# Weight slabs of a hybrid decoder layer moved as two DMAs of half their columns, each with its own semaphore

## The chip, the cores and the metric

One Trainium2 chip; the kernel runs on 8 of its cores at once, as one program with eight sets of inputs. No core talks to another. The metric is device time in microseconds of the slowest core, the median over runs. Each core has the engines TensorE (PE, with its weight loads as PEld), VectorE (DVE), ScalarE (ACT), GpSimd (POOL) and SyncE (SP), and 16 DMA engines.

## What is computed

One inference step of one trunk layer, in float32, for a prompt of 512 tokens and 8 single-token samples with 4096 cached positions each. D is 2048, the input projection has 5120 columns, the MLP 8192.

```python
z = rmsnorm(h, g_mix) @ w_in                       # q | k | v | u | v_g
o = rmsnorm(attend(q, k, v, lam), g_sub) * (1.0 - lam_init)   # differential attention, ALiBi
u, gv = jax.nn.gelu(z_u), rmsnorm(jax.nn.gelu(z_g), g_v)
sg = chunk_gate(u, gv, w_s, b_s)                   # u * (tril(W_s) v_g + b) per group
h = h + jnp.concatenate([attn_out, sg], axis=-1) @ w_out
h = h + jnp.square(jax.nn.relu(rmsnorm(h, g_ffn) @ w_up)) @ w_down
gate = jax.nn.sigmoid(rmsnorm(h, g_ple) @ w_ple_gate)
h = h + (p_i.astype(h.dtype) @ w_ple_proj) * gate
y = rmsnorm(h, g_final)
```

The outputs are y, and the new keys, values and gating rows.

## The kernel before

**Who does what.** Each core owns 64 prompt tokens and one sample (TO = 65 columns). It computes all keys of the prompt for itself, reads the cache pages of its own sample, and passes all weights of the layer through its own SBUF. The weights come in 204 slabs of 128 partitions x 2048 float32 (1 MB, 8 KB a row), each one contiguous block in DRAM. The function `slab_source` says which block slab s is.

**Slots.** Slabs 0 to 43 (40 of the input projection `w_in`, 4 of the prompt's raw inputs `x_keys`) go round three slots, `weight_slot0` to `2`. The 160 slabs of `wide` (from `OUT0` = 44 on; output projection 16, MLP up 64, MLP down 64, gate 16) go round five, since two more fit once earlier tensors are dead: `weight_slot_keys` and `weight_slot_sums`. `previous_holder(s)` is the slab that had the slot before. Each slot has one semaphore `slab_in`, raised by 16 with each landing, and `landed(s)` is the value it has when slab s is there.

**The order of the work** is written out by hand, one program for each engine; they meet in semaphores. SP issues every slab in the order of use (`slab`, from L433 on; the issue is L443), after a wait for the slot's last reader. Other transfers stand between: four parts of `x_rest` at the start, the 2 MB of `wp` ahead of slab 43, and seven small ones (inputs and outputs) behind slab 48.

**Three kinds of slab.** In a unit (`unit`, matmuls at L598) TensorE takes the slab as it is: 16 matmuls of 128x129; `group_done` frees the slot. Of a key slab (K0 to K0+7) and of a wide slab, ScalarE first writes a rounded copy `w_hi` and VectorE the remainder `w_lo`, in two pieces of 128x1024 a slab (half the columns each); TensorE multiplies the pieces. For the keys these are `split_key_hi` (L909) and `split_key_lo` (L1192) and the matmuls L614; for the wide part `split_hi` (L1029), `split_lo` (L1461) and `wide_piece` (L834), 6 matmuls of 128x512 a piece. `w_hi` and `w_lo` are rings of three pieces (W_RING), so ScalarE waits with piece m for the matmuls of piece m-3 (`w_used`). The pieces of the x_keys slabs are not split; they feed `sum_inputs` (L653).

**The cache pages** come by GpSimd's indirect DMAs (L515), 128 rows of 4 KB each, 32 for keys and 32 for values, in rings of three. Key pages are scored by VectorE beside the key units. Value pages are split by ScalarE (L986) and VectorE (L1350) in the same rings `w_hi`, `w_lo` and weighed by TensorE (L673) between the sums over x_keys and the value units.

**Ends of the wide part.** A column group (8 pieces, in MLP down 32) ends in PSUM; VectorE adds it to `res`, or ScalarE takes the relu or the sigmoid (L1099) from it, and its result is transposed back by TensorE a few pieces later.

Of the kernel before, what the change touches and what calls it, by code (L numbers as in the profile page):

```python
# [86 lines left out]
def slot_of(slab):  # L87
    return slab % SLOTS_FIRST if slab < OUT0 else SECOND_ORDER[(slab - OUT0) % SLOTS]
# [16 lines left out]
E_GV = E_K + H  # L105
# [109 lines left out]
def build_layer(nc, t_in, t_out):  # L215
    with ExitStack() as ctx:
        def sem(name):
            return ctx.enter_context(nc.semaphore(name))
# [130 lines left out]
        proj = (acc[:, 1, :], acc[:, 3, :], ps_n, ps_o)  # L349


        slab_in = [sem(f"slab_in{s}") for s in range(SLOTS)]
        group_done = sem("group_done")
        chunk_in = [sem(f"chunk_in{s}") for s in range(2)]
        gains_in, const_in = sem("gains_in"), sem("const_in")
# [74 lines left out]
        @block.sync  # L430
        def _(sp):
            def slab(s):
                held = previous_holder(s)  # L433
                if held >= OUT0:

                    sp.wait_ge(wlo_done, V_PIECES + PIECES_PER_SLAB * (held - OUT0 + 1))
                elif held >= 0:

                    sp.wait_ge(group_done, last_group(held) + 1)
                elif s >= OUT0:  # L440

                    sp.wait_ge(group_done, {SLOT_KEYS: E_GV, SLOT_SUMS: GROUPS}[slot_of(s)])
                sp.dma_start(slot[slot_of(s)][:, :], slab_source(s)).then_inc(slab_in[slot_of(s)], 16)  # L443

            for i in range(2):
                sp.dma_start(x_chunk[:, half(i), :], t_in["x_chunk"][:, half(i), :]).then_inc(chunk_in[i], 16)
            sp.dma_start(gains[:, :], t_in["gains"]).then_inc(gains_in, 16)
            slab(0)
            for i in range(X_PARTS):
                slab(1 + i)  # L450
                sp.dma_start(x_raw[:, x_part(i), TC:T], t_in["x_rest"][:, x_part(i), :]).then_inc(x_rest_in[i], 16)
            for s in range(1 + X_PARTS, OUT0 - 1):
                slab(s)
                if s == V0:

                    slab(OUT0)

            sp.wait_ge(k_used, NPG)
            sp.wait_ge(v_used, NPG)
            sp.dma_start(wp[:, :, :], t_in["w_proj"]).then_inc(late_in, 16)  # L460
            slab(OUT0 - 1)
            for s in range(OUT0 + 1, SLABS):
                slab(s)
                if slot_of(s) == SLOT_SUMS and s < OUT0 + SLOTS:

                    sp.dma_start(res[:, :], t_in["x_tok"]).then_inc(res_in, 16)

                    sp.wait_ge(own_kept, H)
                    sp.wait_ge(acc_left, E_UB)
                    sp.dma_start(t_out["k_own"], k_own[:, :, :]).then_inc(out_k, 16)  # L470
                    sp.dma_start(t_out["v_own"], v_own[:, :, :]).then_inc(out_v, 16)

                    sp.wait_ge(gv_step, 3)
                    sp.dma_start(t_out["gv_s"], gv_s[:, :]).then_inc(out_gv, 16)
                    sp.dma_start(p_own[:, :, :], t_in["p_own"]).then_inc(late_in, 16)
                    sp.dma_start(g_final[:, :], t_in["g_final"].to_broadcast([TO, D])).then_inc(late_in, 16)
            for j in range(OUTS):
                sp.wait_ge(y_ready, j + 1)
                sp.dma_start(t_out["y"][:, j * BANK:(j + 1) * BANK], res[:, j * BANK:(j + 1) * BANK]
                             ).then_inc(out_y, 16)  # L480
            sp.wait_ge(out_y, 16 * OUTS)
            sp.wait_ge(out_k, 16)
            sp.wait_ge(out_v, 16)
            sp.wait_ge(out_gv, 16)
# [87 lines left out]
        def _(pe):  # L572
            def take_slab(s):

                pe.wait_ge(slab_in[slot_of(s)], landed(s))
                return slot[slot_of(s)][:, :].rearrange("p (k n) -> p k n", n=SLAB_K * P if X0 <= s < V0 else P)

            def take_banks(group):
# [294 lines left out]
        def _(act):  # L873
# [27 lines left out]
            def split_key_hi(m):  # L901

                s = K0 + m // 2
                act.wait_ge(slab_in[slot_of(s)], landed(s))
                if m >= W_RING:

                    h, second = (m - W_RING) // 2, (m - W_RING) % 2
                    act.wait_ge(group_done if second else key_half_done, E_K * second + h + 1)
                act.activation(w_hi[:, m % W_RING, :], slot[slot_of(s)][:, m % 2 * PIECE:(m % 2 + 1) * PIECE], ACT.Copy  # L909
                               ).then_inc(whi_done, 1)  # L910
# [108 lines left out]
            def split_hi(m):  # L1019
                s = OUT0 + m // PIECES_PER_SLAB  # L1020
                m_all = V_PIECES + m
                act.wait_ge(slab_in[slot_of(s)], landed(s))

                if m < W_RING:
                    act.wait_ge(v_used, NPG)
                else:
                    act.wait_ge(w_used, m - W_RING + 1)
                at = m % PIECES_PER_SLAB * PIECE
                act.activation(w_hi[:, m_all % W_RING, :], slot[slot_of(s)][:, at:at + PIECE], ACT.Copy  # L1029
                               ).then_inc(whi_done, 1)  # L1030
# [615 lines left out]
```

## Time and profile before

| | us |
|---|---|
| median of 3 runs | 897.59 |
| the three runs | 891.10, 897.59, 928.36 |
| span of the profiled execution (slowest of 8 cores) | 888.3 |
| spans of its other cores | 878.3 to 887.2 |
| TensorE matmul busy | 807.2 (91%) |
| VectorE, ScalarE, GpSimd busy | 636.3, 473.5, 131.6 |

The span runs from the first to the last instruction of the slowest core in one profiled execution. The time of a run is taken around the whole program; for the profiled execution itself only the span is shown, so the runs stand beside it: the lowest is 2.8 us over the span, the median 9.3. Matmuls overlap in their pipeline, so the busy time of TensorE counts overlapped stretches once.

### The profile page before, as it was taken

What the parts mean: (1) busy time and instruction counts of PE and PEld (TensorE: products, weight loads), DVE (VectorE), ACT (ScalarE), POOL (GpSimd) and SP (SyncE); (2) the same over time, 40 slices, a digit from 0 to 9 for tenths busy, and PEclk for the clock granted to TensorE, in tenths of its full rate; (3) what the DMA queues carried; (4) which work ended last, traced back from release to release, by engine and by line L of the source; (5) the groups of instructions that cost most, each with busy time, mean ns of one, the idle gap of its engine ahead of it and who ended that gap; (6) DMA issues with size and microseconds to landing.
All of it is one profiled execution on the core that took longest, in us unless ns stands there. A gap on an engine that the chain in (4) does not pass through costs nothing.

```text
span 888.3 us, 10686 instructions; the slowest of 8 cores (878.3 to 888.3 us)
## 1 busy us (share of the span) xinstructions
PE 807.2 (91%) x4230; PEld 534.8 (60%) x4230; DVE 636.3 (72%) x697; ACT 473.5 (53%) x547; POOL 131.6 (15%) x115
## 2 busy tenths in 40 slices
PE   4698999998999979869999999999999999999884
PEld 4697999997444758635555555555545545454442
DVE  3823898975755433658888887888778878787785
ACT  3424122131234323447877777777767667676774
POOL 2840322222133420000001111011000000000000
PEclk9898999999999999889999999999999999999998
DMA  8977555679576897899999999999999999999980
GB/s 254 296 227 242 202 200 192 219 256 314 199 258 222 263 309 229 272 323 341 341 347 332 345 338 342 329 344 346 336 338 340 343 338 332 343 342 337 335 313 25
DMA packets 42789, 257.68 MB, mean 290 GB/s; under 512 B 4974, under 2 KB 7166, under 8 KB 16370
## 3 DMA queue, kind: packets, MB, share of 16 engines
q1 hardware_dynamic: 33108, 222.47, 74.2%
q0 software_dynamic: 9632, 34.53, 12.1%
q8 instruction: 33, 0.54, 0.3%
q14 instruction: 16, 0.13, 0.1%
HBM read 255.92 MB, written 1.07 MB: 289 GB/s over the span
## 4 chain that ended last, share of the span: by engine, by line
PE 51%; DMA 30%; DVE 8%; ACT 7%; issue 3%; POOL 0%; SPq 0%; ACTq 0%; DVEq 0%
PE acc L834 23%; DMA weight_slot<-wide 11%; PE acc L614 10%; PE acc L598 8%; DMA weight_slot<-w_in 7%; DVE w_lo L1461 6%; ACT w_hi L1029 5%; DMA v_page<-cache_v,rows 4%; PE acc L653 4%; DMA weight_slot_keys<-wide 4%; DMA weight_slot_sums<-wide 3%; DMA weight_slot<-x_keys 1%; DVE w_lo L1350 1%; PE ps_n L673 1%; PE ps_o L673 1%
## 5 line engine op out<-in xcount | busy, mean ns | idle before, releaser
L1461 DVE TENSOR_TENSOR w_lo<-weight_slot,w_hi 128x1024 fp32r<-128x1024 f32 x192 | 235.8, 1243 | 60.0 <-ACT w_hi L1029 57.2
L1029 ACT ACTIVATE w_hi<-weight_slot 128x1024 fp32r<-128x1024 f32 x192 | 201.5, 1058 | 86.8 <-DMA weight_slot<-wide 48.4
L834 PE MATMUL acc<-w_hi,in_hi 128*65 128x512 f32 x384 | 155.3, 404 | 14.6 <-DVE w_lo L1461 13.6
L834 PE MATMUL acc<-w_lo,in_hi 128*65 128x512 f32 x384 | 151.9, 395 | 0.0
L834 PE MATMUL acc<-w_hi,in_lo 128*65 128x512 f32 x384 | 151.6, 395 | 0.0
L834 PE MATMUL acc<-w_hi,hid_hi 128*65 128x512 f32 x256 | 103.9, 406 | 8.5 <-DVE w_lo L1461 7.8
L598 PE MATMUL acc<-x_chunk,weight_slot 128*128 128x129 f32 x640 | 82.7, 293 | 28.1 <-DMA weight_slot<-w_in 27.5
L834 PE MATMUL acc<-w_hi,hid_lo 128*65 128x512 f32 x256 | 100.6, 393 | 0.0
L834 PE MATMUL acc<-w_lo,hid_hi 128*65 128x512 f32 x256 | 100.6, 393 | 0.0
L598 PEld LDWEIGHTS acc<-x_chunk,weight_slot 128*128 128x128 f32 x640 | 80.7, 208 | 30.1 <-DMA weight_slot<-w_in 14.1
L834 PEld LDWEIGHTS acc<-w_hi,in_hi 128*65 128x65 f32 x384 | 52.2, 136 | 73.4 <-DVE w_lo L1461 38.2
L1461 DVE TENSOR_TENSOR w_lo<-weight_slot_keys,w_hi 128x1024 fp32r<-128x1024 f32 x64 | 78.7, 1243 | 22.7 <-ACT w_hi L1029 22.2
L1461 DVE TENSOR_TENSOR w_lo<-weight_slot_sums,w_hi 128x1024 fp32r<-128x1024 f32 x64 | 78.5, 1244 | 19.4 <-ACT w_hi L1029 18.6
L1029 ACT ACTIVATE w_hi<-weight_slot_keys 128x1024 fp32r<-128x1024 f32 x64 | 67.1, 1057 | 28.5 <-DMA weight_slot_keys<-wide 21.3
L1029 ACT ACTIVATE w_hi<-weight_slot_sums 128x1024 fp32r<-128x1024 f32 x64 | 67.1, 1057 | 26.7 <-DMA weight_slot_sums<-wide 15.5
L834 PEld LDWEIGHTS acc<-w_hi,in_lo 128*65 128x65 f32 x384 | 52.3, 136 | 37.4 <-issue 0.8
L986 ACT ACTIVATE w_hi<-v_page 128x1024 fp32r<-128x1024 f32 x32 | 33.6, 1056 | 68.5 <-DMA v_page<-cache_v,rows 68.5
L834 PEld LDWEIGHTS acc<-w_lo,in_hi 128*65 128x65 f32 x384 | 52.5, 137 | 25.8 <-issue 0.6
L834 PEld LDWEIGHTS acc<-w_hi,hid_hi 128*65 128x65 f32 x256 | 34.5, 135 | 49.4 <-DVE w_lo L1461 25.1
L567 POOL TENSOR_TENSOR relu_sq<-relu 65x512 f32<-65x512 f32 x16 | 23.8, 1485 | 272.5 <-ACT relu L1093 272.5
L1350 DVE TENSOR_TENSOR w_lo<-v_page,w_hi 128x1024 fp32r<-128x1024 f32 x32 | 38.7, 1221 | 33.6 <-ACT w_hi L986 33.4
L653 PE MATMUL acc<-wt,weight_slot 128*128 128x512 f32 x128 | 57.3, 594 | 1.4 <-DMA weight_slot<-x_keys 1.4
(226 smaller groups left out, 1059.7 us busy)
## 6 DMA issues: line engine op xcount, KB each, us to landing
weight_slot<-wide SPq DMA_DIRECT2D x96, 1024.0 KB
weight_slot<-w_in SPq DMA_DIRECT2D x40, 1024.0 KB
weight_slot_keys<-wide SPq DMA_DIRECT2D x32, 1024.0 KB, 11.8
weight_slot_sums<-wide SPq DMA_DIRECT2D x32, 1024.0 KB, 11.8
weight_slot<-x_keys SPq DMA_DIRECT2D x4, 1024.0 KB
x_raw<-x_rest SPq DMA_DIRECT2D x4, 770.0 KB, 16.5
wp<-w_proj SPq DMA_DIRECT2D x1, 2048.0 KB
x_chunk<-x_chunk SPq DMA_DIRECT2D x2, 516.0 KB, 4.6
```

Source lines behind the costliest of these rows:

```text
L567: pool.tensor_tensor(relu_sq[:, j % 2, :], relu[:, j % 2, :], relu[:, j % 2, :], ALU.mult).then_inc(relu_squared, 1)
L598: ins = pe.matmul(acc[:, bank, 0:cols], w[:, k, :], moving(k), start=(k == 0), stop=(k == KT - 1))
L614: ins = pe.matmul(acc[:, bank, 0:b - a], w[:, m % W_RING, at], x[:, k, a:b], start=(k == 0 and w is w_hi and x is x_hi), stop=(k == KT - 1 ...
L653: ins = pe.matmul(acc[:, bank, :], x[:, c, ft % SLAB_K * P:(ft % SLAB_K + 1) * P], wt[:, c, :, :].rearrange("p h n -> p (h n)"), start=(c ...
L673: ins = pe.matmul(bank[0:2 * H, :], probs_two[:, g, i, :, :].rearrange("p a c -> p (a c)"), v[:, (K_PIECES + g) % W_RING, i * BANK:(i + 1) ...
L834: ins = pe.matmul(acc[0:TO, bank, :], x[:, t, :], w[:, (V_PIECES + m) % W_RING, k * BANK:(k + 1) * BANK], start=(t == 0 and x is hi and w ...
L986: act.activation(w_hi[:, (K_PIECES + g) % W_RING, :], v_page[:, g % RING, :], ACT.Copy).then_inc(whi_done, 1)
L1029: act.activation(w_hi[:, m_all % W_RING, :], slot[slot_of(s)][:, at:at + PIECE], ACT.Copy).then_inc(whi_done, 1)
L1350: dve.tensor_tensor(w_lo[:, at, :], v_page[:, g % RING, :], w_hi[:, at, :].bitcast(F32), ALU.subtract).then_inc(wlo_done, 1)
L1461: dve.tensor_tensor(w_lo[:, m_all % W_RING, :], slot[slot_of(s)][:, at:at + PIECE], w_hi[:, m_all % W_RING, :].bitcast(F32), ALU.subtract) ...
```

## The change

A slab is no longer moved by one DMA of 128x2048 but by two of 128x1024, its left and its right half, each with a semaphore of its own (`slab_in[slot][i]`). The halves are just the two pieces that ScalarE and VectorE split. Where the slot's previous slab was a wide one, SP waits for each half apart, until `w_lo` of that piece is done. Where it was a slab of the first kind, SP waits once and issues both. ScalarE waits for the half that it splits; TensorE's units and sums wait for both. No arithmetic changes.

```diff
--- before.py
+++ after.py
@@ -349,7 +349,7 @@
         proj = (acc[:, 1, :], acc[:, 3, :], ps_n, ps_o)
 
 
-        slab_in = [sem(f"slab_in{s}") for s in range(SLOTS)]
+        slab_in = [[sem(f"slab_in{s}_{i}") for i in range(PIECES_PER_SLAB)] for s in range(SLOTS)]
         group_done = sem("group_done")
         chunk_in = [sem(f"chunk_in{s}") for s in range(2)]
         gains_in, const_in = sem("gains_in"), sem("const_in")
@@ -431,16 +431,18 @@
         def _(sp):
             def slab(s):
                 held = previous_holder(s)
-                if held >= OUT0:
-
-                    sp.wait_ge(wlo_done, V_PIECES + PIECES_PER_SLAB * (held - OUT0 + 1))
-                elif held >= 0:
-
-                    sp.wait_ge(group_done, last_group(held) + 1)
-                elif s >= OUT0:
-
-                    sp.wait_ge(group_done, {SLOT_KEYS: E_GV, SLOT_SUMS: GROUPS}[slot_of(s)])
-                sp.dma_start(slot[slot_of(s)][:, :], slab_source(s)).then_inc(slab_in[slot_of(s)], 16)
+                for i in range(PIECES_PER_SLAB):
+                    if held >= OUT0:
+
+                        sp.wait_ge(wlo_done, V_PIECES + PIECES_PER_SLAB * (held - OUT0) + i + 1)
+                    elif held >= 0 and i == 0:
+
+                        sp.wait_ge(group_done, last_group(held) + 1)
+                    elif s >= OUT0 and i == 0:
+
+                        sp.wait_ge(group_done, {SLOT_KEYS: E_GV, SLOT_SUMS: GROUPS}[slot_of(s)])
+                    at = slice(i * PIECE, (i + 1) * PIECE)
+                    sp.dma_start(slot[slot_of(s)][:, at], slab_source(s)[:, at]).then_inc(slab_in[slot_of(s)][i], 16)
 
             for i in range(2):
                 sp.dma_start(x_chunk[:, half(i), :], t_in["x_chunk"][:, half(i), :]).then_inc(chunk_in[i], 16)
@@ -572,7 +574,8 @@
         def _(pe):
             def take_slab(s):
 
-                pe.wait_ge(slab_in[slot_of(s)], landed(s))
+                for i in range(PIECES_PER_SLAB):
+                    pe.wait_ge(slab_in[slot_of(s)][i], landed(s))
                 return slot[slot_of(s)][:, :].rearrange("p (k n) -> p k n", n=SLAB_K * P if X0 <= s < V0 else P)
 
             def take_banks(group):
@@ -901,7 +904,7 @@
             def split_key_hi(m):
 
                 s = K0 + m // 2
-                act.wait_ge(slab_in[slot_of(s)], landed(s))
+                act.wait_ge(slab_in[slot_of(s)][m % 2], landed(s))
                 if m >= W_RING:
 
                     h, second = (m - W_RING) // 2, (m - W_RING) % 2
@@ -1019,7 +1022,7 @@
             def split_hi(m):
                 s = OUT0 + m // PIECES_PER_SLAB
                 m_all = V_PIECES + m
-                act.wait_ge(slab_in[slot_of(s)], landed(s))
+                act.wait_ge(slab_in[slot_of(s)][m % PIECES_PER_SLAB], landed(s))
 
                 if m < W_RING:
                     act.wait_ge(v_used, NPG)
```

**SP's queue, at the first refills of a slot by wide slabs** (behind the small transfers; `w_lo_done` is the count of finished remainders). Before:

```order
L471 DMA out_v_own<-v_own_115 128x520
L474 DMA out_gv_s<-gv_s_144 128x8 [waits gv_step]
L475 DMA p_own_145<-p_own 128x130
L476 DMA g_final_74<-g_final 65x2048
L443 DMA weight_slot_keys_68<-wide 128x2048 [waits w_lo_done]
L443 DMA weight_slot2_51<-wide 128x2048 [waits w_lo_done]
L443 DMA weight_slot0_49<-wide 128x2048 [waits w_lo_done]
```

and now, where x2 stands for the two halves, each with its own wait:

```order
L476 DMA out_gv_s<-gv_s_144 128x8 [waits gv_step]
L477 DMA p_own_145<-p_own 128x130
L478 DMA g_final_74<-g_final 65x2048
L445 DMA weight_slot_keys_68<-wide 128x1024 [waits w_lo_done] x2
L445 DMA weight_slot2_51<-wide 128x1024 [waits w_lo_done] x2
L445 DMA weight_slot0_49<-wide 128x1024 [waits w_lo_done] x2
L445 DMA weight_slot1_50<-wide 128x1024 [waits w_lo_done] x2
```

Each 128x2048 issue has become two of 128x1024; the order among slabs and small transfers is as it was.

**ScalarE's queue in the first wide slabs** (`w_used` is the ring of three, `slab_in` a slot's landing). Before, both pieces wait for one landing:

```order
L1029 ACTIVATE w_hi_90<-weight_slot2_51 128x1024 [waits w_used,slab_in2]
L1029 ACTIVATE w_hi_90<-weight_slot0_49 128x1024 [waits w_used,slab_in0] x2
L1029 ACTIVATE w_hi_90<-weight_slot1_50 128x1024 [waits w_used,slab_in1] x2
L1029 ACTIVATE w_hi_90<-weight_slot_sums_67 128x1024 [waits w_used,slab_in4] x2
L1029 ACTIVATE w_hi_90<-weight_slot_keys_68 128x1024 [waits w_used,slab_in3] x2
```

and now each for its own:

```order
L1032 ACTIVATE w_hi_90<-weight_slot2_51 128x1024 [waits w_used,slab_in2_1]
L1032 ACTIVATE w_hi_90<-weight_slot0_49 128x1024 [waits w_used,slab_in0_0]
L1032 ACTIVATE w_hi_90<-weight_slot0_49 128x1024 [waits w_used,slab_in0_1]
L1032 ACTIVATE w_hi_90<-weight_slot1_50 128x1024 [waits w_used,slab_in1_0]
L1032 ACTIVATE w_hi_90<-weight_slot1_50 128x1024 [waits w_used,slab_in1_1]
L1032 ACTIVATE w_hi_90<-weight_slot_sums_67 128x1024 [waits w_used,slab_in4_0]
L1032 ACTIVATE w_hi_90<-weight_slot_sums_67 128x1024 [waits w_used,slab_in4_1]
L1032 ACTIVATE w_hi_90<-weight_slot_keys_68 128x1024 [waits w_used,slab_in3_0]
```

No instruction has moved; the second number in `slab_in2_1` is the half.

## Rows read from the trace of the kernel before

**Rows 1.** Cores of the chip, the fastest and the slowest

```profile
core 3: 878.3 us, clock 0.982
...
core 6: 888.3 us, clock 0.979
```

**Rows 2.** Windows of core 6: stretch, length, busy us (instructions), clock, DMA share, GB/s

```profile
100.00:200.00 100.00, 100.00 (x806) 96.15 (x805) 86.87 (x124) 23.59 (x40) 28.24 (x23) 1.00 0.64 218
...
400.00:500.00 100.00, 96.88 (x432) 54.26 (x430) 86.48 (x84) 78.27 (x88) 7.18 (x5) 1.00 1.00 341
500.00:600.00 100.00, 94.37 (x418) 52.04 (x417) 82.60 (x73) 72.97 (x81) 12.05 (x8) 1.00 1.00 339
```

**Rows 3.** DMA of core 6 from 400 to 840 us

```profile
DMA packets 20500, 149.37 MB, mean 339 GB/s; under 512 B 2282, under 2 KB 2282, under 8 KB 2282
```

**Rows 4.** Chain that ended last in order of time: start us, us, what

```profile
197.44 9.36 DMA weight_slot<-w_in
...
210.78 10.26 DMA weight_slot<-x_keys
...
238.89 6.47 DMA v_page<-cache_v,rows
...
307.11 9.56 DMA v_page<-cache_v,rows
...
319.28 8.26 DMA v_page<-cache_v,rows
...
666.28 2.95 PE acc L834 x12
```

**Rows 5.** Waits from 400 to 840 us: total us, times, longest

```profile
ACT w_hi L1029 <- DMA weight_slot<-wide: 43.8, 52, 1.9
```

**Rows 6.** Tile weight_slot_keys: SP's issues (ns min/median/max), landing

```profile
L443 SPq DMA_DIRECT2D weight_slot_keys<-wide x32: 327/328/632, 254.4 to 848.5; - x32
...
DMA to landing us min/median/max: 7.1/11.8/14.6
```

**Rows 7.** Windows of core 6 near the end, columns as in rows 2

```profile
845.00:850.00 5.00, 3.95 (x17) 1.91 (x16) 4.40 (x5) 3.69 (x5) 0.00 (x0) 1.00 0.75 249
...
855.00:860.00 5.00, 4.16 (x19) 2.12 (x17) 4.07 (x6) 3.46 (x6) 0.00 (x0) 1.00 1.01 419
```

**Rows 8.** Windows of core 7 near the end, columns as in rows 2

```profile
845.00:850.00 5.00, 4.16 (x18) 2.08 (x16) 4.63 (x5) 3.46 (x6) 0.00 (x0) 1.00 1.00 383
...
855.00:860.00 5.00, 5.00 (x24) 2.84 (x22) 4.36 (x4) 4.46 (x5) 0.00 (x0) 1.00 0.36 139
```

**Rows 9.** Waits of SP's queue over the whole span

```profile
SPq L443 <- DVE w_lo L1461: 432.9, 154, 9.5
```

**Rows 10.** Timeline of SP's issues at the start: start us, us, what

```profile
2.13 0.91 SPq L443 DMA_DIRECT2D weight_slot<-w_in  x2
...
3.95 1.67 SPq L443 DMA_DIRECT2D weight_slot<-w_in  x1
```

**Rows 11.** DMA queues on the page: packets, MB, share of 16 engines

```profile
q1 hardware_dynamic: 33108, 222.47, 74.2%
q0 software_dynamic: 9632, 34.53, 12.1%
```

**Rows 12.** Timeline of ScalarE: first and last long waits, two gate sigmoids

```profile
389.79 2.00 ACT L1029 ACTIVATE w_hi<-weight_slot_keys 128x1024 fp32r<-128x1024 f32 x2 [7.22 <-DMA weight_slot_keys<-wide]
...
838.94 1.06 ACT L1029 ACTIVATE w_hi<-weight_slot_sums 128x1024 fp32r<-128x1024 f32 x1 [0.79 <-DMA weight_slot_sums<-wide]
...
853.98 0.67 ACT L1099 ACTIVATE sig<-acc,row_rs 65x512 f32<-65x512 f32 x1
...
866.63 0.67 ACT L1099 ACTIVATE sig<-acc,row_rs 65x512 f32<-65x512 f32 x1
```

**Rows 13.** Timeline of one slab's split: start us, us, engine, what

```profile
803.52 2.01 ACT L1029 ACTIVATE w_hi<-weight_slot 128x1024 fp32r<-128x1024 f32 x2 [0.87 <-DMA weight_slot<-wide]
...
804.61 2.36 DVE L1461 TENSOR_TENSOR w_lo<-weight_slot,w_hi 128x1024 fp32r<-128x1024 f32 x2 [0.70 <-ACT w_hi L1029]
```

## The prediction

> **What bounds the kernel now.** I read the cores first, then stretches of 100 us on the slowest core, then its waits, the DMA rows, and the chain that ended last. The cores stand within 1.2% of each other at one clock [rows 1], so nothing here is a matter of one core. By stretches the kernel has two halves [rows 2]. In 100 to 200 us (the key units) TensorE is busy all the time and the 16 DMA engines only 64% of it. In 400 to 600 us (the wide part: output projection, MLP, gate) the DMA engines are busy all the time, at 341 and 339 GB/s, while TensorE is busy 96.9% and 94.4%.
>
> For the wide part I ask whether DMA truly sets the pace. Between 400 and 840 us 149.37 MB came in at a mean of 339 GB/s [rows 3]; a slab is 128x2048x4 bytes = 1.0486 MB, so one slab takes 1.0486/0.339 = 3.09 us. TensorE needs 2.95 us for a slab's 12 matmuls when nothing holds it up (the row at 666 us, [rows 4]). The DMA is therefore the bound, but only by 0.14 us a slab. In that stretch ScalarE stood waiting at L1029 for a landing 52 times (43.8 us) for slots 0 to 2 alone [rows 5], and a slab lands 11.8 us after its issue (median): 11.8/3.09 = 3.8 slabs are under way all the time [rows 6]. The queue is never empty.
>
> And what limits the DMA? Core 6 draws about 340 GB/s as long as its neighbour, core 7, works too. Where core 6 paused (249 GB/s at 845 to 850) core 7 rose to 383, and where core 7 was nearly done (139 GB/s at 855 to 860) core 6 rose to 419 [rows 7, 8]. One core's engines can thus do 419 with slabs of whole rows; what holds them at 340 is something that the two share. That matters most below: a small cost per packet on an engine is hidden as long as the engine could do 419/340 = 1.23 times its rate.
>
> **Part 1: two issues for one on SP.** 204 slabs become 408 DMAs. An issue takes 0.328 us in the middle of the run [rows 6], so a slab takes 0.66 us of its 3.09 us on SP. SP now spends 432.9 us waiting for w_lo [rows 9]; the extra 160 x 0.33 = 53 us in the wide part lie in that wait. At the start an issue takes 0.91/2 = 0.45 us, and then 1.67 us [rows 10]; the engines work at 1.06 MB of x_chunk meanwhile, so the second half of the first slab, issued 0.45 us later, is not late. Cost 0; if the cover were gone, 1 us.
>
> **Part 2: 4 KB rows for 8 KB ones, and twice as many semaphore packets.** The stretch from 400 to 840 us has 20500 packets [rows 3]: 149 MB are 142 slabs, and 142 x (128 rows + 16 increments) = 20448. It will have twice that. What a 4 KB row costs is not to be seen on a slab, but the cache pages have such rows. Queue 0 (mostly pages) moved 34.53 MB in 12.1% of 16 x 888.3 us = 20.1 KB/us an engine, queue 1 222.47 MB in 74.2% = 21.1 [rows 11]: 5% worse, its small packets included. On the other side, 100 to 200 us, in which k pages and slabs mix, gives 218/0.64 = 341 GB/s per full share, exactly as the wide part's 341/1.00 [rows 2]. Bounds for the 470 us from 390 (where the split's long wait ends, [rows 12]) to 860 (where core 6 still draws 419, [rows 7]): +5% = +24 us; and below nothing, as TensorE is idle 3.1 to 5.6% of the time [rows 2], 4.4% of the 449 us up to the last wait at 839: -20 us. I take 0, by the second row (nearest: slabs are in it) and by the pair's limit, which hides engine costs up to 1.23.
>
> The Trainium skill speaks against this change: DMA: Bandwidth & Descriptors, section "Measured (HBM→SBUF, 128 partitions, SWDGE, issued from GpSimd)", asks for transfers of 1 MiB and up, and its fit for one transfer (2.0 us fixed, plus bytes over 436 GB/s) would make an estimate of 3.2 us for a half and 6.4 us for a slab if they ran one by one; by it whole, 160 slabs would cost 160 x 3.3 = 530 us more. The trace of before has 3.09 us a slab where the same fit gives 4.4, so here that fixed part is overlapped by the 3.8 slabs under way; I let the rule change no term, only stand beside rival A.
>
> **Part 3: refill and split by halves in the wide part.** SP may refill the first half of a slot after the first piece's w_lo and not after the second's. That brings its issue forward by about a piece, 1.2 to 1.7 us, into a queue that already holds 11.8 us of work. No landing comes earlier by it: the bytes set it. ScalarE, however, now gets the first half 1.5 us before the whole. Today both pieces start at the landing, and the second w_lo ends at 804.61 + 2.36 = 806.97, 3.45 us behind the landing at 803.52 [rows 13]; with the first piece done beforehand it would be 1.06 + 1.23 = 2.3 (one split of two, 2.01/2 and 2.36/2, and a hand-over). So each slab is through the splits about 1.1 us sooner after its landing. In a stream bound by landings this is a shift, not a rate: it counts once, at the last landing for which somebody waits. That one is at 838.94; after it ScalarE waits for DMA no more, and a column group takes 12.65 us on TensorE, ScalarE and VectorE (sigmoids at 853.98 and 866.63, [rows 12]). The last 49 us are thus unchanged and the shift is passed on. Bounds 0 (TensorE was behind anyway) and -3 (it also helps at 390 us, where the split stood waiting for 7.2 us). I take -1.0 us.
>
> **Part 4: units and keys before 350 us.** A unit's first matmul waits for both halves, and both are issued on the same release, so nothing starts sooner. Only the key pieces are taken by halves, where TensorE is 100% busy: 0. What can move is the sharing with the cache pages. The two queues are served by the same 16 engines; a page row (4 KB) now competes with 8 KB slab rows. If turns go by packets, half-size slab rows give the pages more. A page is 0.52 MB; at two parts slab to one part page it waits for 1.05 MB more, at one to one for 0.52: 1.5 us sooner at 340 GB/s. Five page landings stand on the chain between 238 and 328 us, of 6.5 to 9.6 us each [rows 4]. Bounds: five times -1.5 = -7.5; and +3, because slabs then land later where they stand on the chain (197 and 210 us, twice 1.5, [rows 4]). How turns go cannot be read from these rows, so I take a fifth, -1.5 us.
>
> **Sum.** 0 + 0 - 1.0 - 1.5 = -2.5 us on a span of 888.3. The profiled span is 2.8 us under the lowest run (891.1) and 9.3 under the median of the runs shown (897.59). I lay the forecast between these two runs, 6 us over the span: 888.3 - 2.5 + 6 = 892 us.
>
> **Rivals.** **A, the slower one: the small rows and the doubled packets cost rate.** Place: every slab of the wide part, engines busy without a gap. Price 5% of 470 us: 892 + 24 = 916, or half of it, 904, where the shared limit hides a part. It decides against me by more than 2% (18 us, about what a measurement of this kernel tells from no change) once the mean of 400 to 840 falls under 326 GB/s. For it: queue 0's row. Against it: the 419 GB/s, and the 341 per share among the pages. Chance 0.13, of which 0.08 is over 2%. **B: halves keep the memory fuller**, the rate rises and TensorE becomes the bound. It can win at most those 20 us of idle time, more likely half: 882. For it: only that TensorE has this to give; against it: the queue is 3.8 slabs deep already. Chance 0.07. (The Trainium skill, DMA: Bandwidth & Descriptors, section "Where 436 GB/s comes from", puts a core's share of HBM at about 358 GB/s where both cores of a pair stream; by that estimate a slab could take 2.93 us, B's case. No stretch of 100 us of before comes there.) **C: pages gain their full turns**, -7.5 in place of -1.5: 892 - 6 = 886. Chance 0.10. **D: slabs lose turns** where they are on the chain (197, 210), +3, and pages gain nothing: 892 + 1.5 + 3 = 896.5. Chance 0.10. **E: the change does nothing**: halves land and leave in pairs, and nothing moves: 894.5, within my own case. My case, 887 to 897: chance 0.60.
>
> **From cases to range.** The range runs from 879 (B, C and some of the spread between runs) to 908 (half of A, and the same spread); it leaves out 0.08 of A and about as much of B and of the spread, and holds 0.83. More than 2% faster needs B nearly whole: 0.03. More than 2% slower is A's full price: 0.08. The rest, 0.89, is within 2%.
>
> **What would show it.** Right: 408 weight DMAs of 512 KB at 0.33 us an issue; DMA share 1.00 and 335 to 345 GB/s in the wide part; landing of a half near 11 us; ScalarE's waits for landings in more and shorter pieces; the last landing at about 865 us on core 6; the gate groups again 12.65 us. Wrong: a rate under 330 (A) or over 347 (B); v_page landing by more than 1.5 us sooner with the stretch 232 to 345 shortened (C); TensorE waiting longer for w_in or x_keys near 200 us (D); or idle DMA in the wide part, which would overthrow the reading that the bytes set the pace.

## The result, and the profile after

| | before | changed | ratio |
|---|---|---|---|
| median of 5 runs each, us | 893.14 (891.1 to 928.36) | 938.66 (922.98 to 949.49) | 1.0343, 95% interval 1.0257 to 1.0429 |
| profiled execution: span, us | 888.3 (core 6) | 921.2 (core 4) | |

The changed kernel is slower by 3.4% (1.0343 x 893.14 = 924 us); the forecast was 892 us, in a range of 879 to 908. (Some executions of an eight-core program show a lower clock on a die; medians are over all executions, while ratios, and the means over executions given below, leave them out.) Cores of the changed kernel, against [rows 1]:

```profile
core 1: 902.1 us, clock 0.988
...
core 4: 921.2 us, clock 0.978
```

All eight lost time, at the same clock. The stretches of core 4, with the columns of [rows 2]:

```profile
100.00:200.00 100.00, 100.00 (x802) 96.16 (x802) 86.14 (x123) 22.72 (x39) 29.86 (x24) 1.00 0.68 217
...
400.00:500.00 100.00, 84.82 (x364) 46.31 (x364) 75.57 (x74) 68.45 (x79) 5.03 (x4) 0.97 1.00 324
500.00:600.00 100.00, 92.27 (x403) 50.20 (x404) 79.80 (x71) 71.31 (x78) 11.53 (x8) 1.00 0.99 324
```

In the wide part the DMA engines are as busy as before (1.00), and move 324 GB/s where they moved 341 and 339. TensorE waits for them more. Where TensorE sets the pace (100 to 200 us) the same 217 GB/s now fill 0.68 of the engines' time, not 0.64: bytes cost more engine time even where the queue isn't full. Over the eight cores it is 221 GB/s in 0.663 before and 214 in 0.670 now, 333 and 319 GB/s per full share. The DMA view of core 4 from 400 to 840 us, against [rows 3]:

```profile
DMA packets 39112, 142.66 MB, mean 324 GB/s; under 512 B 4342, under 2 KB 4342, under 8 KB 39085
...
weight_slot<-wide SPq DMA_DIRECT2D x161, 512.0 KB, 13.5
weight_slot_keys<-wide SPq DMA_DIRECT2D x54, 512.0 KB, 13.6
weight_slot_sums<-wide SPq DMA_DIRECT2D x52, 512.0 KB, 13.5
```

Twice the packets a byte, as the arithmetic of the prediction said (142.66/149.37 x 2 x 20500 = 39158), and 6.7 MB less. A half lands 13.5 us after its issue, a whole slab did after 11.8 [rows 6]. ScalarE's waits for landings in the same stretch, against [rows 5]:

```profile
ACT w_hi L1032 <- DMA weight_slot<-wide: 51.6, 84, 3.3
...
ACT w_hi L1032 <- DMA weight_slot_keys<-wide: 26.3, 27, 7.5
ACT w_hi L1032 <- DMA weight_slot_sums<-wide: 18.2, 27, 1.9
```

SP is still a spectator. Its longest wait, from the waits over the whole span, against [rows 9]:

```profile
SPq L445 <- DVE w_lo L1464: 393.5, 303, 6.4
```

And the timeline of its first issues to the slabs (start us, us, what), against [rows 10]:

```profile
2.14 4.07 SPq L445 DMA_DIRECT2D weight_slot<-w_in  x4
```

The chain that ended last, in order of time. Compare the landings at 203.52 and 219.94 with those at 197.44 and 210.78 in [rows 4]:

```profile
61.88 15.69 DMA weight_slot<-w_in
...
203.52 12.07 DMA weight_slot<-w_in
...
219.94 13.30 DMA weight_slot<-x_keys
...
320.38 9.65 DMA v_page<-cache_v,rows
...
345.13 7.69 DMA v_page<-cache_v,rows
```

The first of these stands against this line of the chain of before, and is 2.8 us longer:

```profile
58.95 12.91 DMA weight_slot<-w_in
```

At the end, ScalarE's last wait for a landing and two gate sigmoids, against [rows 12]:

```profile
871.80 1.06 ACT L1032 ACTIVATE w_hi<-weight_slot_sums 128x1024 fp32r<-128x1024 f32 x1 [0.96 <-DMA weight_slot_sums<-wide]
...
874.18 0.69 ACT L1102 ACTIVATE sig<-acc,row_rs 65x512 f32<-65x512 f32 x1
...
886.85 0.67 ACT L1102 ACTIVATE sig<-acc,row_rs 65x512 f32<-65x512 f32 x1
```

The last landing that anybody waits for is 32.9 us late (871.8 against 838.9), the span is 32.9 us longer, the groups between sigmoids take 12.67 us against 12.65, and the tail is 49.4 us in both. The whole loss lies ahead of that landing. It splits in two. I take means over the eight cores, because one core's share wanders: GB/s from the windows view, and the times at which TensorE starts three stages.

| | GB/s 0:80 | 200:400 | 400:600 | 600:800 | first key matmul | first x_keys matmul | first wide matmul | mean span |
|---|---|---|---|---|---|---|---|---|
| before | 276 | 269.0 | 339.6 | 339.5 | 78.4 | 219.5 | 367.4 | 882.8 |
| changed | 253 | 258.4 | 325.9 | 327.1 | 85.1 | 231.4 | 378.9 | 913.5 |

So the wide part starts 11.5 us later and then takes 19.2 us longer (913.5 - 378.9 against 882.8 - 367.4). By bytes it comes out alike: at 400 us a core of before had 100.8 MB, a changed one 96.4, which at 326.5 GB/s is 13.6 us; and the 156.2 MB that before still had to fetch take 478.4 us at 326.5 and 460.1 at 339.5, another 18.3. Of the late start 6.7 us arise before the first key matmul, 5.2 between it and the x_keys units, and none in the cache pages after them.

Last, the end of the run, in windows with the columns of [rows 2], the answer to [rows 7, 8]. Core 4 of the changed kernel:

```profile
890.00:895.00 5.00, 3.93 (x16) 1.87 (x15) 4.36 (x5) 3.68 (x5) 0.00 (x0) 1.00 1.02 406
```

Its neighbour, core 5, in the same 5 us:

```profile
890.00:895.00 5.00, 5.00 (x23) 2.92 (x22) 4.20 (x4) 4.13 (x6) 0.00 (x0) 1.00 0.61 185
```

With the neighbour down to 185 GB/s, core 4 draws 406 GB/s in the same 4 KB rows: its engines can do far more than 324. Yet with both cores drawing they get 324 each, not 339. That the engines have room turned out to be true, and no help. Theories to tell apart: the loss comes from the number of DMAs and semaphore increments (N); from rows of 4 KB in place of 8 KB (S); from where the rows lie in DRAM, 4 KB taken out of every 8 KB with the other 4 KB fetched by a DMA of its own (P); or from the refill by halves (R). The expectations use these letters. Two more stand in them: L, that the loss is made ahead of the wide part, and C, that it depends on the chip.

### The profile page after: what moved, and what is told of

Its sections match the earlier page's. It is cut to its first block, busy times and chain, and to the rows that moved or that the text cites. A ratio compares the mean times of both kernels' runs of the same rounds, so it can differ in the third digit from the quotient of the medians.

```text
span 921.2 us, 10895 instructions; the slowest of 8 cores (902.1 to 921.2 us)
## 1 busy us (share of the span) xinstructions
PE 810.3 (88%) x4230; PEld 534.5 (58%) x4230; DVE 638.6 (69%) x697; ACT 476.2 (52%) x547; POOL 130.7 (14%) x115
## 3 DMA queue, kind: packets, MB, share of 16 engines
q0 software_dynamic: 9632, 34.53, 11.8%
## 4 chain that ended last, share of the span: by engine, by line
DMA 48%; PE 37%; DVE 7%; ACT 5%; issue 1%; SPq 1%; POOL 0%; DVEq 0%; ACTq 0%
DMA weight_slot<-wide 16%; PE acc L837 11%; PE acc L617 10%; DMA weight_slot_keys<-wide 9%; DMA weight_slot_sums<-wide 9%; DMA weight_slot<-w_in 7%; PE acc L601 7%; DVE w_lo L1464 6%; PE acc L656 5%; DMA v_page<-cache_v,rows 5%; ACT w_hi L1032 4%; DMA weight_slot<-x_keys 1%; DVE w_lo L1353 1%; PE ps_s L636 1%; PE ps_n L676 1%
## 5 line engine op out<-in xcount | busy, mean ns | idle before, releaser
L837 PE MATMUL acc<-w_hi,hid_hi 128*65 128x512 f32 x256 | 104.0, 406 | 13.7 <-DVE w_lo L1464 13.6
L837 PE MATMUL acc<-w_lo,hid_hi 128*65 128x512 f32 x256 | 100.8, 394 | 0.0
L837 PE MATMUL acc<-w_hi,hid_lo 128*65 128x512 f32 x256 | 100.8, 394 | 0.0
## 6 DMA issues: line engine op xcount, KB each, us to landing
weight_slot_keys<-wide SPq DMA_DIRECT2D x64, 512.0 KB, 13.5
```

The lines of the kernel that those rows point to most:

```text
L837: ins = pe.matmul(acc[0:TO, bank, :], x[:, t, :], w[:, (V_PIECES + m) % W_RING, k * BANK:(k + 1) * BANK], start=(t == 0 and x is hi and w ...
```

## The experiments

Ratios are against the kernel before on the same chip. In tables GB/s are means over the eight cores, in 0:80, 400:600 and 600:800 us, of the profiled execution, and the mean span is that of its eight cores.

**First round: take the parts apart.** e1_packed leaves everything of the change and stores each half densely, so a DMA reads one block of 512 KB:

```diff
-  ... slab_source(s)[:, at]).then_inc(slab_in[slot_of(s)][i], 16)
+  ... slab_source(s)[i]).then_inc(slab_in[slot_of(s)][i], 16)
+def _halves(w):
+    return np.ascontiguousarray(w.reshape(-1, P, 2, PIECE).transpose(0, 2, 1, 3))
```

> The changed kernel, with one thing different: in DRAM the two halves of a slab lie one behind the other (each 512 KB without gaps), so a half is read as one dense block and no longer as 4 KB out of every 8 KB. DMAs, semaphores, row sizes (4 KB) and waits are those of the changed kernel. Theory P (the pattern of addresses costs the memory that the cores share): the wide part goes back from 324-330 to 338-342 GB/s, ratio to before 0.995 to 1.005. Theory S (4 KB rows cost, wherever they lie): stays at 324-330 GB/s, ratio about 1.03. Theory N (the number of DMAs and of their increments costs): the same as S, about 1.03.

e2_rows8k keeps two DMAs and 8 KB rows by cutting a slab by partitions, 64 each; both halves are waited for:

```diff
-                    at = slice(i * PIECE, (i + 1) * PIECE)
-  ... slot[slot_of(s)][:, at], slab_source(s)[:, at] ...
+                    at = slice(i * P // 2, (i + 1) * P // 2)
+  ... slot[slot_of(s)][at, :], slab_source(s)[at, :] ...
```

> Two DMAs a slab with a semaphore each, but cut by partitions: 64 rows of the full 8 KB each. Readers wait for both, the refill waits for both pieces. So the number of DMAs and increments is that of the changed kernel (408 weight DMAs), rows and addresses are those of before. Theory N: 324-330 GB/s, ratio about 1.03. Theories S and P: 338-342 GB/s, ratio 1.00. A rate far under 324 would mean that DMAs of 64 partitions spread badly over the 16 engines, and the run would then tell nothing on N.

e7_one_4k is the kernel before, one DMA and one semaphore a slab, on the dense halves, so its rows are 4 KB:

```diff
-  sp.dma_start(slot[slot_of(s)][:, :], slab_source(s)) ...
+  sp.dma_start(slot[slot_of(s)][:, :].rearrange("p (h n) -> p h n", n=PIECE),
+               slab_source(s).rearrange("h p n -> p h n")) ...
```

> The kernel before, one DMA and one semaphore a slab, but its halves lie one behind the other in DRAM, so that the one DMA has to move 256 rows of 4 KB (the trace should show about 128 + 128 + 16 packets a slab). Theory S: as slow as the changed kernel, 324-330 GB/s, ratio about 1.03. Theory N: like before, 1.00. Theory P: in between or like before, since each partition's two rows lie 512 KB apart but all of a slab is read densely.

e3_pair_refill is the changed kernel with both halves of a slot refilled on one release:

```diff
-                    if held >= OUT0:
-                        sp.wait_ge(wlo_done, V_PIECES + PIECES_PER_SLAB * (held - OUT0) + i + 1)
+                    if held >= OUT0 and i == 0:
+                        sp.wait_ge(wlo_done, V_PIECES + PIECES_PER_SLAB * (held - OUT0 + 1))
```

> The changed kernel with the refill of a wide slot as before: SP waits for both pieces of the old slab and then issues the two halves back to back. Theory R (it is the refill by halves that costs, by the order in which halves of different slabs queue): ratio back to 1.00 to 1.01. Theories P, S and N: no change from the changed kernel, 324-330 GB/s, ratio 1.03 to 1.035.

| | median us | mean span | GB/s | what differs |
|---|---|---|---|---|
| e1_packed | 914.22 | 895.2 | 272 / 333 / 333 | 2 DMAs, 4 KB, dense |
| e7_one_4k | 913.35 | 895.8 | 272 / 333.5 / 334 | 1 DMA, 4 KB, dense |
| e3_pair_refill | 925.40 | 908.7 | 261 / 330 / 330.5 | 2 DMAs, 4 KB of 8 KB |
| e2_rows8k | 1090.99 | 1076.8 | about 206 / 224 / 265 | 2 DMAs of 64 partitions, 8 KB |

The kernel before had 899.65 here (median of 7); its mean span is 882.8 in its profile and 881.7 over this round's executions. That e7 moves rows of 4 KB, and has no more increments than before, shows in its packets from 400 to 840 us on core 6, against [rows 3]:

```profile
DMA packets 38087, 147.07 MB, mean 334 GB/s; under 512 B 2234, under 2 KB 2234, under 8 KB 38064
```

The kernel with one DMA and one semaphore (e7) and the one with two (e1) are alike, which speaks for S over N. Both beat e3, which differs from e1 in the place of the rows (and in its refill): P. e1's rate of 333 lies between what P alone (338 to 342) and S alone (324 to 330) had led to expect, so both seem to count. e3 should have come back to a ratio of 1.00 to 1.01 if the refill were the cause; its median is 1.029 times that of before, so R doesn't explain the loss. On another chip than the changed kernel, and with one profile each, this settles nothing finer. e2 misses what it was made for: it costs 22% (ratio 1.2193, 1.1950 to 1.2436) with engines that hardly rest. Its stretch from 400 to 600 us on core 2:

```profile
400.00:600.00 200.00, 137.33 (x589) 79.05 (x588) 106.81 (x109) 90.66 (x110) 7.51 (x5) 0.92 1.01 228
```

A DMA of 64 partitions is another, dear thing, so e2 says nothing about N, as its expectation had allowed for.

**Second round: place and size.** e4_wide_only halves only slabs of the wide part, e5_early_only only those before it. Both have this, with the comparison turned round in e5:

```diff
+def halved(slab):
+    return slab >= OUT0
...
+                for i in range(PIECES_PER_SLAB if halved(s) else 1):
...
+                    at = slice(i * PIECE, (i + 1) * PIECE) if halved(s) else slice(0, KT * P)
```

> Halves only for the 160 wide slabs; the 44 slabs before them are whole again (one DMA, 8 KB rows). Theory P+S (the rate that the cores share falls wherever halves are moved): the wide part at 324-330 GB/s and the first 80 us as in before (about 276 GB/s), so some 20 of the 30 us of loss are left: ratio 1.02 to 1.03. A rival L (the loss is made at the start, where the queue of small rows delays the first slabs, and only carried on): ratio 1.00 to 1.01.

> Halves only for the 44 slabs before the wide part; the 160 wide slabs are whole. Theory P+S: wide part at 338-341 GB/s, first 80 us at 245-260 GB/s, the key units begin 5 to 8 us later and the wide part 10 to 13 us: ratio 1.010 to 1.015. Rival L: ratio 1.03. Together with the run before it should give the loss of the changed kernel (about 1.034).

e8_quarters moves each slab by four DMAs of 2 KB rows, two on each semaphore:

```diff
-  sp.dma_start(... [:, at] ...)
+                    for j in range(2):
+                        at = slice(i * PIECE + j * BANK, i * PIECE + (j + 1) * BANK)
+                        sp.dma_start(... [:, at] ...)
```

> The changed kernel with each half moved by two DMAs of 512 columns (2 KB rows out of every 8 KB), on the same semaphore: four DMAs a slab. Theory P+S goes on in the same direction: the wide part under 320 GB/s, ratio 1.05 to 1.10. If the loss came from halves as such (two semaphores, refill in two steps) and not from the rows' length and place: 324-330 GB/s as with halves, ratio 1.03.

| | median us | ratio (95%) | mean span | GB/s |
|---|---|---|---|---|
| e4_wide_only | 907.74 | none taken, see the third round | 889.9 | 274 / 332 / 332 |
| e5_early_only | 902.25 | 1.0054 (1.0014 to 1.0093) | 891.0 | 264 / 340 / 340.5 |
| e8_quarters | 950.78 | 1.0648 (1.0541 to 1.0756) | 939.2 | 252 / 315 / 317 |

In the wide part the rate follows the rows used there: with whole slabs in the wide part e5 has 340 again, with halves there e4 has 332, with quarters it is 315. Halves in the early part delay the wide part by 10.3 us (377.7 against 367.4), as expected, yet the ratio shows a loss of half a per cent, less than the 1.0 to 1.5% expected. The ratio goes by the slowest core; by the mean of all cores e5 loses more, 8.4 us (891.6 against 883.2 over the executions of this round), and e4 as much (891.6). The median of before was 898.68 here, so e4's is 1.0% above it; its four times (896.69 to 918.41) are too scattered to tell that from the 2 to 3% expected.

**Third round: the disputed ones side by side, timed together on one chip.** r_after is the changed kernel, r_packed is e1, r_one_4k is e7, r_wide_only is e4; no code is new.

> The changed kernel once more, unchanged, on the same chip as the next three: 1.034 was measured on another chip than the experiments, whose two parts (halves in the wide part alone, halves ahead of it alone) seem to come to less than 1.034 together. Theory P+S: ratio 1.03 again, wide part 324-330 GB/s. Rival C (the loss depends on the chip, or on where the weights come to lie): ratio 1.01 to 1.02 and 330-333 GB/s.

> Halves that lie densely in DRAM, as in the first experiment, beside the changed kernel on one chip. Theory P: some 333 GB/s and 10 to 15 us less than the changed kernel. If only the rows' length counts (S): the same time as the changed kernel within 3 us.

> One DMA a slab with 4 KB rows, beside the others on one chip. Theory S alone, with nothing for the number of DMAs: within 3 us of dense halves, 333-334 GB/s in the wide part, ratio 1.01 to 1.02. If two DMAs a slab cost something of their own, it is faster than dense halves by more than 3 us.

> Halves in the wide part alone, beside the changed kernel on one chip. Theory P+S: the wide part at the changed kernel's rate, so that the changed kernel is slower than this one just by what the early slabs cost, 5 to 13 us. Rival L (early delay is the main part): this one near ratio 1.00 and the changed kernel 20 us or more behind it.

| | median us | ratio (95%) | GB/s | first wide matmul | mean span |
|---|---|---|---|---|---|
| r_after | 926.79 | 1.0386 (1.0349 to 1.0423) | 259 / 328.5 / 329 | 380.3 | 911.5 |
| r_packed | 911.21 | 1.0211 (1.0108 to 1.0314) | 273 / 331 / 330 | 371.3 | 896.8 |
| r_one_4k | 909.22 | 1.0213 (1.0178 to 1.0247) | 272 / 333 / 332 | 373.5 | 898.9 |
| r_wide_only | 913.51 | 1.0154 (1.0103 to 1.0205) | 270.5 / 329 / 329 | 366.4 | 896.4 |

The windows view of one stretch, 400 to 600 us on core 2, for four kernels. Before:

```profile
400.00:600.00 200.00, 192.35 (x850) 106.80 (x849) 169.37 (x156) 151.80 (x169) 20.26 (x14) 1.00 1.00 340
```

The changed kernel, r_after:

```profile
400.00:600.00 200.00, 177.38 (x771) 97.80 (x771) 156.10 (x145) 138.88 (x155) 16.56 (x11) 0.97 1.00 329
```

r_packed, two DMAs of dense halves:

```profile
400.00:600.00 200.00, 190.73 (x826) 102.09 (x825) 165.68 (x153) 148.94 (x165) 19.24 (x13) 1.00 1.00 331
```

r_one_4k, one DMA with rows of 4 KB:

```profile
400.00:600.00 200.00, 190.46 (x833) 104.89 (x832) 166.13 (x153) 149.40 (x166) 19.23 (x13) 1.00 1.00 334
```

N falls: one DMA with one semaphore and two with two cost the same, 1.0213 and 1.0211, within an interval of about 1% either way (by the mean of all cores over the executions, two DMAs are 1.3 us faster here and 2.7 us slower in the first round). As these two differ in the refill and the splits by halves as well, R falls with N, unless two effects offset each other. S holds: with one DMA as in before and the rows shortened, 2.1% are lost. (The place of the rows changed with it: a partition's two rows now lie 512 KB apart, each beside its neighbours' rows. The fourth round takes that away.) P holds: rows of 4 KB out of every 8 cost 1.0386 where dense ones cost 1.0211, and their intervals don't meet. In the wide part P can't be read from these kernels: 329 stands against 331 to 333, but the same kernel had 332 as e4 and has 329 as r_wide_only. Ahead of it P is plain. With whole early slabs (before, e4, r_wide_only) the wide part starts at 364.1 to 367.4 us, with dense 4 KB rows (e1, e7, r_packed, r_one_4k) at 371.3 to 373.5, and with 4 KB out of every 8 (the changed kernel, e3, e5, r_after) at 377.7 to 380.3.

The changed kernel is 15.1 us behind r_wide_only by the mean span, more than the 5 to 13 expected of the early slabs.

**Fourth round: the stream by itself.** These kernels leave out all computation and write zeros to the outputs: SP only fetches 160 wide slabs, 4 MB under way, into slots that nobody reads. A refill waits only for the landing before it in its slot, so S and P stand alone, free of splits, TensorE and cache pages.

```diff
s_rows8k        slot[:, :]        <- wide[s]            one DMA of 1 MB, rows of 8 KB
s_rows4k        slot[:, at]       <- wide[s][:, at]     two of 512 KB, 4 KB out of every 8
s_rows4k_dense  slot[:, at]       <- wide_halves[s][i]  two of 512 KB, dense
s_rows16k       slot[:, :]        <- wide_pairs[s]      80 DMAs of 2 MB, rows of 16 KB
```

> No computation at all: SP streams the 160 wide slabs whole (128 rows of 8 KB) through four slots, each refilled as soon as it has landed; the outputs are zeros. It measures the rate that all eight cores get at once, with nothing else in the queues. Theory P+S: 338-342 GB/s a core, as in the wide part of the kernel before; 168 MB in some 495 us. If the pace of the wide part was set by the consumers and not by the memory, it is faster: 350 GB/s or more.

> The same stream with the halves of the changed kernel: 4 KB out of every 8 KB, a semaphore each, 4 MB in flight as before. Theory P+S: 326-330 GB/s, 3.0 to 4.0% less than whole slabs. If the loss needs the consumers (late refills, hand-overs): equal to whole slabs within 0.5%.

> The same stream with halves that lie densely in DRAM. Theory P: between the two others, 331-334 GB/s; S alone: the same as the halves of the changed kernel; no effect of the rows at all: as whole slabs.

> The other direction: 80 slabs of 128 rows of 16 KB through two slots of 2 MB, again 4 MB in flight. If the rate goes with the length of a row (quarters 315, halves 331, whole 340 GB/s), twice the row should give 343-346 GB/s; if 8 KB is already at what the memory gives, 339-341.

| | time us | against s_rows8k | GB/s 50:450, mean of 8 cores |
|---|---|---|---|
| s_rows8k | 507.87 | | 343 |
| s_rows4k | 527.68 | +3.9% | 331 |
| s_rows4k_dense | 519.38 | +2.3% | 334 |
| s_rows16k | 503.56 | -0.8% | 345 |

The windows view of core 0 from 50 to 450 us (length, POOL, clock, DMA share, GB/s), of s_rows8k:

```profile
50.00:450.00 400.00, 0.00 (x0) 1.00 1.00 343
```

The same of s_rows4k:

```profile
50.00:450.00 400.00, 0.00 (x0) 1.00 1.00 331
```

And of s_rows4k_dense:

```profile
50.00:450.00 400.00, 0.00 (x0) 1.00 1.00 334
```

Last, the DMA view of the whole of s_rows4k on core 4:

```profile
DMA packets 46592, 168.88 MB, mean 321 GB/s; under 512 B 5309, under 2 KB 5309, under 8 KB 46525
```

With no consumer at all the rate falls as it does in the wide part of the kernels: 343, 334 (dense) and 331 here, 340, 331 to 333 and 329 there. R is thus not needed to explain the wide part. That the whole times agree as well (2.3 and 3.9% here, ratios of 1.021 and 1.039 there) is partly chance, since the kernels lose some of theirs ahead of the wide part. In s_rows4k_dense every DMA reads one block of 512 KB, as every DMA of s_rows8k reads one of 1 MB, so its loss is that of shorter rows (and, as N fell, not of more DMAs). Each stream ran once, so these have no interval: with dense halves all eight cores have 334, with halves out of whole slabs they have 328 to 335, so S is surer here than P. All four rates came within 1 GB/s of what was expected; 350 or more, the sign that the consumers set the pace, did not come.

## Why the prediction was wrong, point by point

**What bounds the kernel: right.** From 400 to 800 us the DMA share is 0.99 to 1.02 in every kernel but e2, where it is 0.97 to 1.02, and time follows rate.

**Part 1, two issues for one, cost 0: right in the middle, slightly short at the start.** Issues take 0.328 us and SP still waits 393.5 us for w_lo (432.9 before, minus 39 where I worked out 53). At the start four issues took 4.07 us, 1.02 each, not 0.45. In 0:10 us the cores then moved 135 GB/s against 162, 0.26 MB or about 1 us, the price given for the case that the cover was gone. That the issues are the reason isn't shown: r_one_4k, with one issue a slab, moved 149 there, and e8_quarters, with four, 157.

**Part 2, cost 0: this is the step that failed.** The packets doubled as worked out. The reasoning was "I take 0, by the second row ... and by the pair's limit, which hides engine costs up to 1.23". Its premise stood: the engines can still do 406 when the neighbour draws 185. The conclusion did not follow. It took the shared limit to be a fixed number of bytes that comes in place of the engine's costs. But the rate with all cores drawing moves with the length and place of rows: 345, 343, 334 and 331 GB/s in the streams for 16 KB, 8 KB, 4 KB dense and 4 KB out of 8. The engines' own rate moved as well, by about as much. With 8 KB rows a full share carried 419/1.01 = 415 GB/s beside a weak neighbour [rows 7], with 4 KB rows 406/1.02 = 398, and with the 2 KB rows of e8_quarters 332/0.88 = 377, on core 0 while core 1 drew 25:

```profile
918.00:922.00 4.00, 4.00 (x19) 2.25 (x17) 3.49 (x3) 3.54 (x4) 0.00 (x0) 1.00 0.88 332
```

That is 4% for the first halving; with both cores drawing it was 340 to 327, also 4%. So the spare rate hid nothing. As an estimate from the streams, an engine has 382 ns for a row of 8 KB at 343 GB/s and 196 ns for one of 4 KB at 334: 2 x 196 - 382 = 10 ns for each row more. Whether that time is spent in the engine or in what the cores share isn't shown; the windows beside a weak neighbour are 4 or 5 us long, with neighbours that draw differently.

The size of the term: 0 was forecast, 18.3 to 19.2 us were measured in the wide part. My bound of +24 us (queue 0 moves 5% less per engine time than queue 1, [rows 11]) held it. I called the other row nearer (341 per full share among pages, [rows 2]), but it mixes pages with slabs, it leaves the engines a third of their time, and it is one core's: the mean of the eight was 333 there against 340 in the wide part, a loss of 2%. Quick to see in hindsight: queue 0's row was the only one in which 4 KB rows stand nearly by themselves.

The Trainium skill, DMA: Bandwidth & Descriptors, section "Measured (HBM→SBUF, 128 partitions, SWDGE, issued from GpSimd)", asks for transfers of 1 MiB and up. (The fit for one transfer that the prediction used stands on the same page of the Trainium skill in the section "Anatomy of one DMA — SWDGE (gpsimd) path"; it is for DMAs issued from GpSimd, and these are issued from SP.) The rule is half borne out: the changed kernel is below it and slower, but r_one_4k, with DMAs of 1 MiB and 4 KB rows, is as slow as r_packed with 512 KB ones (1.0213, 1.0211). The size of a DMA did nothing that shows here; the length of its rows did.

**Part 3, -1.0 us: the mechanism shows, the gain doesn't.** Splits of two halves of a slab on core 4, against [rows 13]:

```profile
805.32 1.06 ACT L1032 ACTIVATE w_hi<-weight_slot 128x1024 fp32r<-128x1024 f32 x1 [0.44 <-DMA weight_slot<-wide]
806.42 2.53 DVE L1464 TENSOR_TENSOR w_lo<-weight_slot,w_hi 128x1024 fp32r<-128x1024 f32 x2 [0.27 <-ACT w_hi L1032]
806.63 1.06 ACT L1032 ACTIVATE w_hi<-weight_slot 128x1024 fp32r<-128x1024 f32 x1 [0.24 <-DMA weight_slot<-wide]
```

The second half's split starts at its landing, at 806.63, and its w_lo ends at 806.42 + 2.53 = 808.95, 2.3 us behind, just the 2.3 that I worked out against 3.45. But r_packed (by halves) is not seen to be faster than r_one_4k (by slabs) at ratios of 1.0211 and 1.0213; 1 us in 900 is less than these can tell, so the gain is neither shown nor excluded. The tail was unchanged, as said (49.4 us).

**Part 4, -1.5 us: the wrong sign, and mis-sized.** The page landings didn't gain: five stand on the chain, of 7.7 to 10.5 us each, where before had five of 6.5 to 9.6 [rows 4], and the stage from the first x_keys matmul to the first wide one took 147.5 us against 147.9. The slabs lost, as rival D had it for the landings at 197 and 210 us: 12.07 and 13.30 us for 9.36 and 10.26, and the stage that they stand in grew by 5.2 us. What I had nowhere is the beginning: 6.7 us later at the first key matmul, where the units' weights come through a nearly full queue too (from 20 to 80 us the engines are busy 0.91 of the time in both kernels, and move 267 GB/s for 291). I had written "nothing starts sooner" and not asked whether it lands later. My bound of +3 for this part was too small: 11.5 us. e5, r_packed and r_after tell where they come from: start of the wide part +10.3, +3.9 and +12.9 us, so most of it goes away with dense halves. (Profiles with the same early part differ by about 3 us in this.)

**The sum and the rivals.** -2.5 us was forecast; the mean core lost 30.7, of which 19.2 in the wide part and 11.5 ahead of it. Rival A, with a chance of 0.13, was the true one in place and in sign: a rate under 330 was its mark, and the mean of 400 to 840 us fell to 324 on core 4, under the 326 of its criterion (over the eight cores it is 326 to 327). Its 24 us stood for the wide part alone. Its reason is half right: the small rows cost, which are the doubled packets of data; the doubled DMAs and increments don't show. D's mark, longer waits for w_in and x_keys near 200 us, came too, so the loss is A and more than D together. B is excluded (the rate fell), so are C and E. A half landed after 13.5 us, not the 11 named as the sign of being right.

**What stays open.** The parts don't add up cleanly: wide alone 1.5%, early alone 0.5%, both 3.9%. Part of that is the slowest core, by which the ratios go. By the mean of all cores over the executions of each round, against before in the same round, early alone costs 8.4 us, wide alone 14.4 (8.4 in the second round, which says how far such a figure can be trusted), and both 29.8. That leaves 7 us or more. Some of it is visible: between 200 and 400 us r_after moves 254 GB/s, with e5 at 260 and r_wide_only at 270, so by 400 us it lacks 4.9 MB where the two together lack 3.6, that is 4 us. The remainder isn't explained. Nor is why the place in DRAM costs most ahead of the wide part, or which part of the path (the engine, DRAM, or the way to it that two cores share) prices a row.

## What to carry to other kernels

When the profile shows DMA engines full and two neighbouring cores capped together, don't count an engine's spare rate as cover for smaller rows. Here the rate that each core got fell by 2 to 3% from rows of 8 KB to dense ones of 4 KB, and by 7% to 2 KB out of every 8. If halves are wanted for earlier landings, lay them out densely in DRAM (1.0211 in place of 1.0386), cut by columns and not by partitions, and count first whether anyone gains by an earlier half while the stream is bound by bytes. And a row of the profile in which the new access stands nearly by itself outweighs one in which it is mixed with the old.

## What the runs showed of the hardware

- A column cut cost 2 to 4%, a partition cut 22%: DMAs of 64 partitions with 8 KB rows got 224 GB/s a core at full DMA share from 400 to 600 us (265 from 600 to 800), where 128 partitions got 340.
- Two DMAs of 512 KB and two semaphores in place of one of 1 MB cost nothing that could be told from zero in a queue that is always full (1.0211 and 1.0213).
- With all cores drawing, a core got 345 GB/s in rows of 16 KB, 343 in rows of 8 KB and 334 in dense rows of 4 KB; beside a weak neighbour the rate fell with the row's length as well (415, 398 and 377 GB/s per full share for 8, 4 and 2 KB).
- Busy share does not show it: the kernels here read 0.97 to 1.02 in the wide part, at 224 to 340 GB/s. Only GB/s beside the share does.
